# Final RMSNorm applied per token after the transposes, with its sums of squares as columns from TensorE, two engines evicting and five stores from SyncE

## What was changed

The sum of squares is no longer one product over all tokens. TensorE multiplies tiles of squares, as weights, with a column of ones, which gives one sum per token with the tokens on partitions: three columns in bank 7. GpSimd adds squares 0 to 6 only, and the squares of tile 7 enter by their own products. `rstd` is then made over 128x3 elements. VectorE multiplies each tile of `x` by its gain alone, in place, and TensorE turns these. The evictions, four on ScalarE and two on VectorE, multiply each token row by its `rstd`. Five stores leave from SyncE: four of 256 KB (half the features of 128 tokens) and one of 32 KB. A load of ScalarE's function table is also placed in the last round of the down-projection, ahead of the last two squares. Everything ahead of that is unchanged.

```diff
--- before.py
+++ after.py
@@ -271,6 +271,8 @@
         E_IN0, E_OUT0, E_UP0, E_DN0, E_IN1, E_OUT1, E_UP1, E_DN1, E_END = np.cumsum(
             [0, 28, 8, 44, 8, 34, 8, 44, 8]).tolist()
 
+        y_bank = {(0, 0): 4, (0, 1): (E_DN1 + 4) % RING, (1, 0): 5, (1, 1): 6, (2, 0): (E_DN1 + 5) % RING, (2, 1): (E_DN1 + 6) % RING}
+
         def first_col(u):
 
             return H if u == U_IN1 + 1 else P * (u % 2)
@@ -423,6 +425,19 @@
                     sp.wait_ge(sem("q_mult"), 2 * (n - CRING) + 2)
                     c_load(n)
             ffn_loads(1, U_UP1, U_DN1)
+
+            def y_store(t, half, name, value):
+                sp.wait_ge(sem(name), value)
+                cols = slice(512 * half, 512 * half + 512)
+                sp.dma_start(y_prompt[0, P * t:P * t + P, cols], y_rows[t][:, cols]).then_inc(sem("x_landed1"), 16)
+
+            y_store(0, 0, "y_out", 1)
+            y_store(1, 0, "y_scaled", 9)
+            y_store(0, 1, "y_out", 3)
+            sp.wait_ge(sem("y_scaled"), 10)
+            sp.dma_start(y_sample.rearrange("b o n -> (b o) n"), y_rows[2][0:NB, :]).then_inc(sem("x_landed1"), 16)
+            y_store(1, 1, "y_out", 4)
+            sp.wait_ge(sem("x_landed1"), 16 * (1 + 5))
 
 
         @block.gpsimd
@@ -450,7 +465,7 @@
 
             def add_squares(stage):
 
-                for k in range(1, KT):
+                for k in range(1, KT - 1 if stage == 4 else KT):
                     pool.wait_ge(sem("sq_ready"), 8 * stage + k + 1)
                     if k > 1:
                         pool.wait_ge(sem("sq_added"), 7 * stage + k - 8)
@@ -784,6 +799,12 @@
 
             out_inputs(1, U_OUT0, G_FFN)
 
+            def final_rows(n, t, half):
+                act.wait_ge(sem("x_t"), KT + n + 1)
+                rows_t = NB if t == 2 else P
+                A(y_rows[t][0:rows_t, 512 * half:512 * half + 512], bank[y_bank[t, half]][0:rows_t, :], ACT.Copy,
+                  scale=rstd[0:rows_t, t:t + 1]).then_inc(sem("y_out"), 1)
+
             def ffn_act(l, stage, u_up, u_dn, g_next, dst_next):
                 rsqrt_seed("rms", stage + 1, var[:], nwt[:], rstd[:])
 
@@ -838,6 +859,8 @@
                         if c == 0 and j == 1:
                             h_hi(FT - 2, 0, FT - 2)
                             h_hi(FT - 1, 0, FT - 1)
+                    if g_next is None and c == 3:
+                        act.preload_act_table_set("natural_log_exp_and_others")
                     for t in range(2):
                         norm_in(stage + 1, 2 * c + t, g_next, dst_next)
                     if c == 0:
@@ -974,16 +997,12 @@
             out_inputs(3, U_OUT1, G_FFN + 8)
             ffn_act(1, 3, U_UP1, U_DN1, None, None)
             n_stored += 3
-            rsqrt_seed("rms", 5, var[:], nwt[:], rstd[:])
-            for t in range(3):
-                rows_t = NB if t == 2 else P
-                dst = y_sample.rearrange("b o n -> (b o) n") if t == 2 else y_prompt[0, P * t:P * t + P]
-                for half in range(2):
-                    act.wait_ge(sem("x_t"), KT + 2 * t + half + 1)
-                    A(y_rows[t][0:rows_t, 512 * half:512 * half + 512], bank[2 * t + half][0:rows_t, :], ACT.Copy).then_inc(sem("y_out"), 1)
-                act.wait_ge(sem("y_out"), 2 * t + 2)
-                act.dma_start(dst, y_rows[t][0:rows_t, :]).then_inc(sem("stored"), 16)
-            n_stored += 3
+            rsqrt_seed("rms", 5, var[:, 0:3], nwt[:, 0:3], rstd[:, 0:3])
+            act.wait_ge(sem("h1_rstd"), 2)
+            final_rows(0, 0, 0)
+            final_rows(2, 2, 0)
+            final_rows(3, 0, 1)
+            final_rows(5, 1, 1)
             act.wait_ge(sem("stored"), 16 * n_stored)
             act.wait_ge(sem("row_stored"), 32)
 
@@ -1461,10 +1480,27 @@
             mix_lo(H - 1)
             out_proj(3, U_OUT1, E_OUT1, G_FFN + 8, actB)
             ffn_dve(1, 3, U_UP1, U_DN1, E_UP1, E_DN1, None, None)
-            rms(4)
+            def gained(k):
+                dve.wait_ge(sem("sq_ready"), 32 + k + 1)
+                dve.wait_ge(sem("x_ready"), 32 + k + 1)
+                V.tensor_scalar(x[:, k, :], x[:, k, :], gains[:, G_FIN + k:G_FIN + k + 1], None, ALU.mult
+                                ).then_inc(sem("y_scaled"), 1)
+
+            def final_rows(n, t, half):
+                dve.wait_ge(sem("x_t"), KT + n + 1)
+                rows_t = NB if t == 2 else P
+                V.tensor_scalar(y_rows[t][0:rows_t, 512 * half:512 * half + 512], bank[y_bank[t, half]][0:rows_t, :],
+                                rstd[0:rows_t, t:t + 1], None, ALU.mult).then_inc(sem("y_scaled"), 1)
+
             for k in range(KT):
-                V.scalar_tensor_tensor(sq[:, k, :], x[:, k, :], gains[:, G_FIN + k:G_FIN + k + 1], rstd[:], ALU.mult, ALU.mult
-                                       ).then_inc(sem("y_scaled"), 1)
+                gained(k)
+            dve.wait_ge(sem("ss_done"), 5)
+            V.tensor_scalar(var[:, 0:3], bank[7][:, 0:3], 1.0 / D, EPS, ALU.mult, ALU.add).then_inc(sem("rms_var"), 1)
+            dve.wait_ge(sem("rms_var"), 5)
+            newton("rms", 5, var[:, 0:3], nwt[:, 0:3], rstd[:, 0:3])
+            V.tensor_copy(nwt[0:1, 0:1], rstd[0:1, 0:1]).then_inc(sem("h1_rstd"), 1)
+            final_rows(1, 1, 0)
+            final_rows(4, 2, 1)
 
         @block.tensor
         def _(pe):
@@ -1927,18 +1963,39 @@
                 row_bcast(bank[h % 4][:, 0:T], h, m3[:]).then_inc(sem("rstd_b"), 1)
             out_proj(3, U_OUT1, E_OUT1, ("mix1_lo", 0))
             ffn_pe(1, 3, U_UP1, U_DN1, E_UP1, E_DN1)
-            sum_squares(4)
-            for t in range(3):
-                for half in range(2):
-                    claim(2 * t + half, "y_out", 2 * t + half + 1)
-                    for c in range(4):
-                        k = 4 * half + c
-                        pe.wait_ge(sem("y_scaled"), k + 1)
-                        if t < 2:
-                            ins = TR(bank[2 * t + half][:, P * c:P * c + P], sq[:, k, P * t:P * t + P], ident)
-                        else:
-                            ins = TR(bank[2 * t + half][0:NB, P * c:P * c + P], sq[:, k, TP:T], ident)
-                    ins.then_inc(sem("x_t"), 1)
+
+            def y_turn(t, half):
+                claim(y_bank[t, half], *y_free[t, half])
+                for c in range(4):
+                    k = 4 * half + c
+                    pe.wait_ge(sem("y_scaled"), k + 1)
+                    if t < 2:
+                        ins = TR(bank[y_bank[t, half]][:, P * c:P * c + P], x[:, k, P * t:P * t + P], ident)
+                    else:
+                        ins = TR(bank[y_bank[t, half]][0:NB, P * c:P * c + P], x[:, k, TP:T], ident)
+                ins.then_inc(sem("x_t"), 1)
+
+            def row_squares(k, first):
+                for t in (2, 0, 1):
+                    rows_t = NB if t == 2 else P
+                    ins = M(bank[7][0:rows_t, t:t + 1], sq[:, k, P * t:P * t + rows_t], ones[:, 0:1], start=first and t == 2,
+                            stop=not first, skip_group_check=True)
+                return ins
+
+            y_free = {(0, 0): ("y_out", 1), (1, 0): ("y_scaled", 9), (2, 0): ("y_out", 2), (0, 1): ("y_out", 3),
+                      (2, 1): ("y_scaled", 10), (1, 1): ("y_out", 4)}
+            y_turn(0, 0)
+            claim(7, "rms_var", 5)
+            pe.wait_ge(sem("sq_added"), 27)
+            M(bank[7][:, 2:3], sq[:, 0, 0:P], ones[:, 0:1], start=True, stop=True)
+            row_squares(0, True)
+            y_turn(1, 0)
+            pe.wait_ge(sem("sq_ready"), 40)
+            row_squares(KT - 1, False).then_inc(sem("ss_done"), 1)
+            y_turn(2, 0)
+            y_turn(0, 1)
+            y_turn(2, 1)
+            y_turn(1, 1)
 
 
 _INS = ["x_prompt", "x_sample", "cache_k", "cache_v", "page_table", "state_ret", "state_mlstm_C", "state_mlstm_n",
```

## What the kernel has to compute

```python
def rmsnorm(x, g):
    xf = x.astype(F32)
    y = xf * lax.rsqrt(jnp.mean(xf * xf, axis=-1, keepdims=True) + EPS)
    return (y * g.astype(F32)).astype(x.dtype)

def reference(...):
    ...
    for l in range(DEPTH):
        ...
        y, buf = conv_ffn(xp, ...)
        xp = xp + y
        ...
    y_prompt = rmsnorm(xp, final_norm_g)
    y_sample = rmsnorm(xs, final_norm_g)
```

## The kernel as it stood

| what | us |
|---|---|
| measured time, median (lowest to highest) | 925.23 (925.05 to 926.03) |
| span of the profiled execution, first to last instruction | 919.2 |
| PE busy, DVE busy, ACT busy in it | 837.7 (91%), 608.2 (66%), 424.1 (46%) |
| last down-projection matmul starts on the chain | 903.72 |
| product with ones (L1500, two instructions) on the chain | 905.67 to 906.37 |
| `var`, Ln, Exp and three Newton steps, each 128x264 | 0.45, 0.43, 0.43, 0.45, 0.45, 0.45 |
| the last 12 transposes of prompt rows (L1938) on the chain | 3.30 |
| table loads by the line that makes them for `rsqrt` (L605) | 7 of 1.283 each |
| mean of the six evictions on ScalarE (L983) | 0.591 |

### Profiler output for the unedited kernel

The page is one execution under the profiler, slowest core; times in us unless marked ns, Lnnn a source line. Parts: engine busy times, 40 slices in busy tenths (PEclk is TensorE's granted clock), DMA queues, the critical chain, the costliest instruction groups (busy, mean ns, idle before and its releaser), DMA issues.

```text
span 919.2 us, 16897 instructions
## 1 busy us (share of the span) xinstructions
PE 837.7 (91%) x6146; PEld 754.2 (82%) x6146; DVE 608.2 (66%) x921; ACT 424.1 (46%) x712; POOL 259.2 (28%) x226
## 2 busy tenths in 40 slices
PE   3899995987959999999999999879959999999996
PEld 2888883651549999999999999856649999999995
DVE  3678986561166988886557556464686988887542
ACT  3544323332226655555545334454335655555443
POOL 6155956730103322221100000531222322221010
PEclk9999996576769999999999999965879999999998
DMA  9946679754554555544566668203435555554631
GB/s 274 306 139 215 197 235 338 255 188 128 193 183 139 187 181 182 182 142 155 172 184 198 179 181 242 92 24 92 138 117 179 165 182 180 180 157 142 184 103 48
DMA packets 153637, 159.83 MB, mean 174 GB/s; under 512 B 10768, under 2 KB 135324, under 8 KB 153566
## 3 DMA queue, kind: packets, MB, share of 16 engines
q1 hardware_dynamic: 144976, 152.13, 52.8%
q10 hardware_dynamic: 7742, 5.30, 1.9%
q0 software_dynamic: 864, 1.68, 0.7%
HBM read 150.76 MB, written 8.50 MB: 173 GB/s over the span
## 4 chain that ended last, share of the span: by engine, by line
PE 80%; DVE 8%; ACT 4%; SPq 3%; issue 3%; DMA 2%; POOL 0%; ACTq 0%; DVEq 0%
PE bank L1489 22%; PE bank L1490 21%; PE bank L1491 21%; PE bank L1704 2%; DMA w_raw<-in_ab_w_in 2%; DVE w_lo L1008 1%; PE bank L1882 1%; PE bank L1835 1%; PE bank L1663 1%; DVE sc_all L1063 1%; ACT w_hi L592 1%; SPq L317 1%; SPq L337 1%; PE bank L1857 1%; PE bank L1846 1%
## 5 line engine op out<-in xcount | busy, mean ns | idle before, releaser
L1008 DVE TENSOR_TENSOR w_lo<-w_raw,w_hi 128x1024 fp32r<-128x1024 f32 (+2 forms) x230 | 296.6, 1292 | 91.8 <-ACT w_hi L592 91.5
L592 ACT ACTIVATE w_hi<-w_raw 128x1024 fp32r<-128x1024 f32 (+2 forms) x230 | 227.8, 992 | 260.9 <-PE bank L1491 253.3
L1489 PE MATMUL bank<-actB_hi,w_hi 128*128 128x264 f32 x704 | 200.1, 284 | 0.0
L1490 PE MATMUL bank<-actB_lo,w_hi 128*128 128x264 f32 x704 | 199.5, 283 | 0.0
L1491 PE MATMUL bank<-actB_hi,w_lo 128*128 128x264 f32 x704 | 199.3, 283 | 0.0
L1489 PE MATMUL bank<-actA_hi,w_hi 128*128 128x264 f32 x624 | 183.9, 295 | 9.5 <-DVE w_lo L1008 6.6
L1490 PE MATMUL bank<-actA_lo,w_hi 128*128 128x264 f32 x624 | 179.1, 287 | 0.0
L1491 PE MATMUL bank<-actA_hi,w_lo 128*128 128x264 f32 x624 | 178.8, 287 | 0.0
L1489 PEld LDWEIGHTS bank<-actA_hi,w_hi 128*128 128x128 f32 x624 | 120.0, 192 | 17.2 <-issue 13.4
L1490 PEld LDWEIGHTS bank<-actB_lo,w_hi 128*128 128x128 f32 x704 | 132.6, 188 | 0.1
L1489 PEld LDWEIGHTS bank<-actB_hi,w_hi 128*128 128x128 f32 x704 | 132.6, 188 | 0.1
(11 more groups left out here) (341 smaller groups left out, 1141.6 us busy)
## 6 DMA issues: line engine op xcount, KB each, us to landing
w_raw<-in_ffn_w SPq DMA_DIRECT2D x44, 1024.0 KB, 5.3
kv<-in_cache_k SPq DMA_DIRECT2D x64, 256.0 KB, 4.2
w_raw<-in_c_w_in SPq DMA_DIRECT2D x16, 1024.0 KB, 5.6
w_raw<-in_ab_w_in SPq DMA_DIRECT2D x14, 1024.0 KB, 7.1
w_raw<-in_ffn_w SPq DMA_DIRECT2D x16, 768.0 KB, 4.4
w_raw<-in_ffn_w SPq DMA_DIRECT2D x16, 640.0 KB, 4.1
w_raw<-in_cache_v SPq DMA_DIRECT2D x24, 256.0 KB, 4.8
v_far<-in_cache_v SPq DMA_DIRECT2D x16, 256.0 KB, 4.8
```

What stands on the lines that cost most here:

```text
L592: A(whi[u % RING][:, 0:nk, :], raw[u // 2 % RING][:, 0:nk, first_col(u):first_col(u) + P], ACT.Copy).then_inc(sem("hi_ready"), 1)
L1008: V.tensor_tensor(wlo[u % RING][:, 0:nk, :], raw[u // 2 % RING][:, 0:nk, first_col(u):first_col(u) + P], whi[u % RING][:, 0:nk, :].bitcast ...
L1489: M(bank[b][:, 0:T], hi[:, k, :], src[0][:, k0 + k, :], start=first and k == 0, stop=False)
L1490: M(bank[b][:, 0:T], hi[:, k, :], src[1][:, k0 + k, :], start=False, stop=False)
```

## Measured

The kernel needs nearly the same time, 0.49% less.

The changed kernel takes 919.64 us (median of 12 runs, 916.50 to 923.65) against 925.14 us for the kernel before (12 runs, 919.52 to 935.28). The ratio is 0.9951, with a 95% interval of 0.9928 to 0.9974. It is not the quotient of the two medians, which is 0.9941: by the ratio the kernel is 0.49% or 4.5 us faster (2.4 to 6.7 us by the interval), while the medians are 5.5 us apart. Some executions have a lower granted clock and a longer time, and the ratios leave them out while the medians of a comparison hold them. The predicted 922.5 us had the direction right, but 919.64 lies under its range of 921.0 to 924.0.

The account below looks back on a forecast made before the run. The serial tail, limited by TensorE's order, was to bound it: sums near 910.0, `rstd` 911.2, transposes 913.2, last eviction 913.8, plus 2.6 us of store, end 916.5 instead of 919.2. Predicted time 922.5 us, range 921.0 to 924.0.

Parts of the forecast that it names:

- TensorE's order of transposes and column products: Serial tail after the last down-projection: claimed as the new limit, putting the sums near 910.0 us.
- the sums of squares ready near 910.0: Tail, after eight transposes and the column products on TensorE: sums ready near 910.0 us, `rstd` near 911.2.
- 1.1 us for the group: Tail, the four transposes between column products: 1.1 us, priced at 3.30/12 each.
- 0.19 to 0.34 us a pass: Tail, column products: two passes each with such a load, so 0.4 us a product at full clock, 0.7 at half.
- 0.415 us a tile: Tail, VectorE's scaling: starts at 904.33 at this pace, so the first four transposes end near 906.2.
- fall midway through the column products: Tail, TensorE: the granted clock, which fell in this idle tail before, was expected to fall midway here.
- `rstd` in 1.2 us: Tail, after the sums: `rstd` on 128x3 in six small operations and the handovers, estimated 1.2 us, ready near 911.2.
- the table load stays and ends before the sums are ready: Tail, ScalarE: the second table load, if it stays, ends before the sums are ready.
- the last ends at 913.8, bound by transposes: Tail, evictions shared by two engines: remaining transposes (about 3.2 us) end near 913.2, the last ScalarE eviction at 913.8.
- 2.6 us for the last store: End of the tail: 2.6 us from the last store's issue for 256 KB, against 2.2 before; end at 916.5.
- a tail 2.7 us shorter: Whole tail: the end at 916.5, which is 2.7 us less than 919.2.
- The path to slower: Tail, column products: load and product don't overlap at half clock, five take 6.9 us, time 927.0 us; chance of slower 0.03.

## Looking back

### Why the prediction had the right direction and too small a gain

**The main cause.** The rearrangement of the norm gives most of the gain, and the new evictions and stores the rest. With the norm alone changed, the stretch from the start of the last residual add to the end (the tail) went from 15.33 to 12.24 us; with the new evictions and stores alone it went to 14.62; with both, to 11.29. In all four kernels `rstd` is ready 5.33 to 5.34 us after the add: the sums now come later (3.86 us after it, against 2.52 before), and the narrow `rstd` makes up for that. What shrank is the work behind `rstd`: 7.72 us of scaling, transposes and evictions before, 2.43 us of evictions after. Scaling by gain and transposes now run beside the sums and `rstd`.

Two runs price parts of this. With `rstd` widened again to 264 columns, the tail rose by 1.24 us. With all transposes held back until `rstd`, it rose by only 0.84 us, to 12.13, which is still 3.20 us less than before: `rstd` then came 3.95 us after the add, the scaling was done ahead of it, and two engines evicted. So to transpose ahead of `rstd` is worth 0.84 us, with the clock that the transposes meet in it. How the other 3.20 us divide between the narrow `rstd`, the scaling and the evictions was not tried one by one.

**Where the limit lies.** The prediction said that only the tail behind the last down-projection matters, that TensorE's order of transposes and column products (tiles of squares times a column of ones) sets when the sums of squares are ready, and that `rstd` and the evictions follow. The chain of waits of the changed kernel shows this order.

**The step that failed most: the sums of squares ready near 910.0 in the profile before, which is 6.1 us after the add.** They were ready 3.86 us after it. The order in this term was right and its size was not. Three prices in it were too high:
- The transposes were priced at 0.275 us each, the mean of 12 in 3.30 us. Those twelve ran at a granted clock of 0.52 on average, and the first four of them waited for scaled tiles. The four between the column products ran at full clock and took 0.49 us, 0.12 each, where I had 1.1 us for the group. At the half clock four that waited for nothing took 0.85 us, 0.21 each, in the kernel with the norm alone. So the clock is the larger part of the error and the waits the smaller. The 16 that were left behind the sums ran at the half clock and took 3.2 us, as forecast.
- The float32 column products were priced by the length of their weight loads, 0.19 to 0.34 us a pass. Loads and products of successive passes overlap: 14 passes took 0.13 + 0.66 + 0.67 = 1.46 us, 0.10 each, where the sum had 2.7 us (906.2 to 910.0, less 1.1 for the transposes). This is the largest part. The trace of the kernel before already showed the overlap, in the same products of an earlier stage: four passes took 0.82 us from the first load to the last product, at a clock that fell from 1.00 to 0.50 on the way.

```profile
600.36 0.73 PEld L1859 LDWEIGHTS bank<-ones,tok_k 128*128 128x128 f32 x4
600.47 0.71 PE L1859 MATMUL bank<-ones,tok_k 128*128 128x1 f32 x4
```

- The scaling by gain was priced at 0.415 us a tile, by the old operation that multiplies by two operands, one of them a tensor. The new one took 2.22/8 = 0.28 us, and it started 0.35 us after the start of the add, before the add had ended, and not 0.46. The first four transposes ended 1.88 us after the start of the add where the forecast had 2.33. The Trainium skill ("VectorE: DVE Perf Modes", section "Mode 2×_2P — use both read ports for one tensor") says that a float32 operation with one tensor source in SBUF can run at twice the rate, and one with two tensors can't. The trace agrees in direction; per tile it is a factor of 1.5.

Together these are 0.6 + 1.2 + 0.45 us, the 2.3 us by which the sums came sooner.

**The clock.** The prediction let the clock fall midway through the column products. It did fall, about 3.9 us after the add, as in the kernel before, but by then the products were done, since they were cheap. All of them ran at 2.4 GHz. That a held clock alone would do the work is ruled out as far as tried: in the kernel before with products of no use added, the clock stayed full until 8.8 us after the add and the tail was 15.35 us. The last 16 transposes of that kernel still ran mostly at the half clock, so what the clock would be worth to them stays open.

**`rstd` in 1.2 us.** It took 1.47 us (910.47 to 911.94, with the copy that tells ScalarE of it). Near, and on the other side. That the table load stays and ends before the sums are ready came true: it ended at 908.79, and the sums were ready at 910.47.

**The evictions: the last ends at 913.8, bound by transposes, which is 9.9 us after the add.** It ended 7.76 us after the add, bound by ScalarE itself: four evictions back to back in 2.39 us. It was close, as the profile ends the last transposes at 913.65 and ScalarE turns to their bank at 913.71. The early sums made this difference.

**2.6 us for the last store.** It took 3.24 us (914.66 to 917.9), and it was issued 0.29 us after its eviction ended, since SyncE was still issuing the sample's store. The DMA's rates, 40 slices of 0.25 us from 911 to 921: first the busy share in tenths and the rate of the changed kernel, then the rate of the kernel with the new evictions and stores alone, where the stores are further apart:

```profile
DMA  0000000000799999999655530000000000000000
GB/s 0 0 0 0 0 0 0 0 0 0 295 377 385 352 401 377 377 369 385 213 221 213 197 148 16 0 0 0 0 0 0 0 0 0 0 33 0 0 0 0
GB/s 0 0 0 0 0 0 0 0 0 0 0 0 0 0 336 377 328 8 262 385 360 41 0 0 303 393 336 98 49 90 393 401 164 0 0 0 0 0 0 0
```

In the changed kernel data flow without a gap from 913.5 to 917.0, and from 915.75 on at about half the rate and half the busy share. By then some 0.83 MB had moved (the sum of the slices), which is what the four stores ahead of it hold (three of 256 KB and the sample's 32 KB), so the slow stretch is the last store alone. In the other kernel the last store took 2.49 us, close to the estimate, and moved at 393 and 401 GB/s. Its data began about 1.0 us after its issue there and 1.1 us here, so it hardly waited behind the others: most of the 0.75 us more is the half rate. The changed kernel once more (3.18 us) and the one with the wide `rstd` (3.23 us) show the same. Why the last part runs at half the rate was not tried.

**The sum and the range.** I forecast a tail 2.7 us shorter; it is 4.04 us shorter. The sums came 2.3 us sooner than forecast, `rstd` 2.0 and the last eviction 2.2 sooner, and the store's later issue and longer run gave 0.8 back. Those 4.04 us alone would have put the time at 921.1 to 921.2, at the lower end of the range but inside it. The medians are 1.5 us further apart, and by the ratio the gain is 4.5 us, 0.5 us more than the tail. That part is not located, and the interval of 2.4 to 6.7 us does not tell it from nothing: the time ahead of the tail differs by up to 6.7 us between profiles of kernels whose code there is the same or nearly so (903.87 to 910.55 us), and a second comparison of the same two kernels gave a ratio of 0.9915 (0.9879 to 0.9950). A range of 3 us around one sum had no room for this.

**The path to slower** (load and product of each pass one after the other at half the clock, 927.0 us) was far off: passes took 0.10 us at the full clock, and the four of the earlier stage, in part at half the clock, 0.82 us together; one after the other they would have taken 4 x 0.69 = 2.8 us.

### What to carry to other kernels

Where a whole row's statistic gates a serial end, take it out of the way of everything that doesn't need its value: scale by the per-feature gain and transpose first, make the statistic narrow (one column per token), and apply it in the eviction that has to be done anyway. Price an operation from rows in which it waited for nothing, at the clock that it will run at, and by the time from one start to the next: a mean at half the clock that held waits gave twice the true cost here, and so did the length of a load that overlaps. When the compute end gets shorter, its stores bunch up, so read the rate of the last one in the trace: here it moved at half the rate of the others and took 0.75 us longer than where the stores were apart.

### What the runs showed of the hardware

- Float32 products of a 128x128 tile with one column followed each other every 0.10 to 0.11 us per pass at 2.4 GHz (six passes in 0.66 us, two of them with a load of 8 columns), although a load of 128 columns is recorded as 0.19 us there.
- Transposes of 128x128 float32 that waited for nothing took 0.12 us each at 2.4 GHz (four in 0.49) and 0.21 us at 1.2 GHz (four in 0.85, in the kernel with the norm alone).
- VectorE multiplied a tile of 128x264 float32 by a column of gains in 0.28 us. With a second tensor operand (the wide `rstd`) the tile took 0.41 us.
- An eviction from PSUM that also scales took ScalarE 0.60 us when four were back to back (three of 128x512 and one of 8x512 in 2.39), and VectorE 0.73; the plain one on VectorE took 0.68.
- Four stores of 256 KB and one of 32 KB that left almost together moved at 295 to 401 GB/s for 2.25 us and then, the last store alone, at 148 to 221 GB/s for 1.25 us; spaced out, the last store reached 393 and 401 GB/s.
- The granted clock rose from 0.50 to 1.00 while TensorE did nothing but transposes. In the kernel with the new evictions and stores alone it was 0.50 from 911.4 to 916.0, 0.82 in the next 0.5 us and 1.00 after, and four transposes took 0.85 us before and 0.45 us after.
